# Feed forward in pairs of steps: a new order of chunks and of the lists of TensorE and ScalarE

### Which function is being tuned?

```python
D_MODEL = 1024
SEQ = 512
D_FF = 2816
CONV_WIDTH = 3

def conv_ffn(h, w_up, conv_w, conv_b, w_down):
    S_ = h.shape[1]
    gate, val = jnp.split(h @ w_up, 2, axis=-1)
    gp = jnp.pad(gate, ((0, 0), (CONV_WIDTH - 1, 0), (0, 0)))
    conv = conv_b
    for t in range(CONV_WIDTH):
        conv = conv + conv_w[t] * gp[:, t:t + S_]
    return (jax.nn.silu(conv) * val) @ w_down

# in reference():
        x = layer_norm(DEEPNORM_ALPHA * x + y, ln_g[i, 0], ln_b[i, 0])
        f = conv_ffn(x, ffn_w_up[i], ffn_conv_w[i], ffn_conv_b[i], ffn_w_down[i])
        x = layer_norm(DEEPNORM_ALPHA * x + f, ln_g[i, 1], ln_b[i, 1])
```

### Which lines change?

The chunks of the feed forward, and the lists of TensorE and ScalarE, are put in another order. Behind a start of three single steps, TensorE takes two values, two gates, two down products (of the pair before, shifted by LAG = 2) and two turns. The last pair (steps 9 and 10) has its turns between the remaining down products. The list of VectorE, the buffers and all instructions themselves stay as they are.

```diff
--- before.py
+++ after.py
@@ -78,11 +78,10 @@
     order += [("local", p) for p in range(PAIRS)]
     order += [("v", k) for k in range(KT)]
     order += [("out", p) for p in range(PAIRS)]
-    order += [("value", 0), ("value", 1), ("gate", 0)]
-    for c in range(1, UPS + LAG):
-        order += [("gate", c)] if c < UPS else []
-        order += [("value", c + 1)] if c + 1 < UPS else []
-        order += [("down", c - LAG)] if c >= LAG else []
+    order += [("value", 0), ("value", 1), ("value", 2), ("gate", 0), ("gate", 1), ("gate", 2), ("down", 0)]
+    for a in range(3, UPS, 2):
+        order += [("value", a), ("value", a + 1), ("gate", a), ("gate", a + 1), ("down", a - LAG), ("down", a + 1 - LAG)]
+    order += [("down", c) for c in range(UPS - LAG, UPS)]
     return order
 
 
@@ -934,16 +933,26 @@
             last.then_inc(x1_halo_turned, 1)
             value_up(2)
             gate_up(0)
-            for c in range(1, UPS):
-                gate_up(c)
-                turn_up(c - 1)
-                if 1 < c < UPS - 1:
-                    value_up(c + 1)
-                if LAG <= c < UPS - 1:
-                    down(c - LAG)
-            down(UPS - 3, [0])
+            gate_up(1)
+            turn_up(0)
+            gate_up(2)
+            down(0)
+            turn_up(1)
+            turn_up(2)
+            for a in range(3, UPS, 2):
+                value_up(a)
+                value_up(a + 1)
+                gate_up(a)
+                gate_up(a + 1)
+                if a + 1 < UPS - 1:
+                    down(a - LAG)
+                    down(a + 1 - LAG)
+                    turn_up(a)
+                    turn_up(a + 1)
+            turn_up(UPS - 2)
+            down(UPS - 4)
             turn_up(UPS - 1)
-            down(UPS - 3, [1])
+            down(UPS - 3)
             down(UPS - 2)
             down_last()
 
@@ -1132,16 +1141,25 @@
             store_value(0)
             high_halo()
             store_value(1)
-            for c in range(UPS):
-                store_gate(c)
-                if c + SPLITS < UPS:
-                    high_half(gate0 + c + SPLITS, 0)
-                if 1 <= c < UPS - 1:
-                    store_value(c + 1)
-                if c + SPLITS < UPS:
-                    high_half(gate0 + c + SPLITS, 1)
-                if c >= 1:
-                    gate(c - 1)
+            store_gate(0)
+            high(gate0 + SPLITS)
+            store_gate(1)
+            high_half(gate0 + 1 + SPLITS, 0)
+            store_value(2)
+            high_half(gate0 + 1 + SPLITS, 1)
+            gate(0)
+            store_gate(2)
+            high(gate0 + 2 + SPLITS)
+            for a in range(3, UPS, 2):
+                gate(a - 2)
+                store_value(a)
+                store_value(a + 1)
+                gate(a - 1)
+                for c in (a, a + 1):
+                    store_gate(c)
+                    if c + SPLITS < UPS:
+                        high(gate0 + c + SPLITS)
+            gate(UPS - 2)
             gate(UPS - 1)
             sc.wait_ge(final_ready, 1)
             sc.dma_start(out[:, S:], z[OWN:, :]).then_inc(stored, 16)
```

### What did one profiled run look like?

One profiled execution on the slowest core, in us unless ns is written; L12 is line 12 of the kernel. 1 busy time (PEld: TensorE's weight loads), 2 busy tenths in 40 slices (PEclk: granted clock), 3 DMA queues, 4 the chain that ended last, 5 costly groups with the idle time before them and its releaser, 6 DMA issues.

```text
span 334.3 us, 6479 instructions; the slowest of 8 cores (330.7 to 334.3 us)
## 1 busy us (share of the span) xinstructions
PE 319.4 (96%) x2737; PEld 263.9 (79%) x2737; DVE 198.7 (59%) x353; ACT 114.8 (34%) x224; POOL 84.0 (25%) x53
## 2 busy tenths in 40 slices
PE   3969999999999999999999999999999999999992
PEld 3949977878788878888889988888658977888651
DVE  0244456896886985998598652212446785556244
ACT  1102534344215614251533742212710754333110
POOL 0010453276636393466622000000010000000001
PEclk9997999999999999999999999999999999999998
DMA  7999999999972617082519899999999999998001
GB/s 164 311 311 326 335 330 324 332 339 330 344 217 113 189 64 251 2 251 55 199 47 296 294 314 319 344 341 345 324 370 294 331 336 338 350 326 310 4 2 31
DMA packets 13292, 84.45 MB, mean 253 GB/s; under 512 B 1616, under 2 KB 2384, under 8 KB 4048
## 3 DMA queue, kind: packets, MB, share of 16 engines
q1 hardware_dynamic: 13184, 83.91, 76.0%
q10 hardware_dynamic: 80, 0.13, 0.1%
HBM read 83.77 MB, written 0.26 MB: 251 GB/s over the span
## 4 chain that ended last, share of the span: by engine, by line
PE 68%; issue 23%; DMA 5%; SPq 2%; DVE 1%; POOL 0%; POOLq 0%; ACT 0%; DVEq 0%
PE bank L585 9%; PE bank L586 9%; PE bank L587 9%; DMA ring<-in_w 5%; PE bank L733 5%; PE bank L569 4%; PE bank L599 3%; PE bank L741 2%; PE bank L675 2%; PE bank L676 2%; PE bank L677 2%; PE bank L609 2%; PE bank L608 2%; PE bank L610 2%; PE bank L812 2%
## 5 line engine op out<-in xcount | busy, mean ns | idle before, releaser
L1157 DVE TENSOR_TENSOR ring_low<-ring,wh 128x1024 fp32r<-128x1024 f32 x34 | 56.4, 1692 | 23.1 <-ACT wh L979 22.9
L979 ACT ACTIVATE wh<-ring 128x1024 fp32r<-128x1024 f32 x50 | 50.3, 1048 | 8.1 <-DMA ring<-in_w 5.6
L585 PE MATMUL bank<-inputs,wh 128*128 128x512 f32 x128 | 51.5, 402 | 0.0
L586 PE MATMUL bank<-inputs,wh 128*128 128x512 f32 x128 | 50.6, 396 | 0.0
L587 PE MATMUL bank<-inputs,ring_low 128*128 128x512 f32 x128 | 50.6, 396 | 0.0
L1451 POOL TENSOR_TENSOR ring_low<-ring,wh 128x1024 fp32r<-128x1024 f32 x16 | 45.4, 2856 | 10.8 <-ACT wh L979 10.8
L1465 POOL TENSOR_TENSOR krot<-krot 128x512 f32<-128x512 f32 x16 | 24.9, 1554 | 44.0 <-DVE krot L1187 44.0
L585 PEld LDWEIGHTS bank<-inputs,wh 128*128 128x128 f32 x128 | 24.0, 188 | 6.2 <-issue 0.8
L587 PEld LDWEIGHTS bank<-inputs,ring_low 128*128 128x128 f32 x128 | 24.0, 188 | 5.8
L1002 ACT ACTIVATE p<-p,stats 128x128 f32<-128x128 f32 (+1 forms) x24 | 9.9, 413 | 53.9 <-DVE stats L1220 53.9
L586 PEld LDWEIGHTS bank<-inputs,wh 128*128 128x128 f32 x128 | 24.1, 188 | 5.2
(11 more groups left out here) (187 smaller groups left out, 633.9 us busy)
## 6 DMA issues: line engine op xcount, KB each, us to landing
ring<-in_w SPq DMA_DIRECT2D x52, 1024.0 KB, 17.2
later<-in_w SPq DMA_DIRECT2D x18, 1024.0 KB, 16.5
xnat<-in_xnat SPq DMA_DIRECT2D x1, 2048.0 KB, 17.0
norms<-in_norms SPq DMA_DIRECT2D x1, 1921.0 KB, 13.5
xrest<-in_xt SPq DMA_DIRECT2D x2, 632.0 KB, 24.9
ring<-in_first SPq DMA_DIRECT2D x4, 256.0 KB, 6.2
ring<-in_w SPq DMA_DIRECT2D x2, 512.0 KB, 9.0
later<-in_w SPq DMA_DIRECT2D x2, 512.0 KB, 25.7
```

What stands on the lines that cost most here:

```text
L585: mm(o, high[:, k, cs], inputs[:, :, 0, k, :], start=k == 0, stop=False)
L586: mm(o, high[:, k, cs], inputs[:, :, 1, k, :], start=False, stop=False)
L979: act_(wh[m % SPLITS][:, hs], slot(n)[:, hs], ACT.Copy).then_inc(high_ready, 1)
L1157: tt(slot_low(n)[:, hs], slot(n)[:, hs], wh[m % SPLITS][:, hs].bitcast(F32), ALU.subtract).then_inc(low_dve, 1)
```

### How long did it take before?

| | us |
|---|---|
| time before, median of 2 runs (lowest, highest) | 334.75 (334.38, 335.12) |
| profiled execution, its own time | 336.45 |
| its span, slowest core (all cores) | 334.3 (330.7 to 334.3) |
| PE busy, of the span | 319.4 (96%) |
| DVE busy | 198.7 (59%) |
| ACT busy | 114.8 (34%) |
| DMA moved | 84.45 MB, mean 253 GB/s |

### Did it help?

The edit hardly moved the run time (+0.38%).

| | before | after |
|---|---|---|
| median of all timed executions, us | 335.47 | 336.80 |
| ratio, undisturbed executions (95% interval) | | 1.0038 (1.0024 to 1.0052) |
| span of the slowest core in the profiled execution, us | 334.3 | 334.3 |
| median span of the cores, die 0 and die 1, us | 331.9, 331.7 | 333.0, 333.8 |

In some executions of the kernels the cores of a die show a lower granted clock and the time is 12 us longer or more; the ratios and the mean spans leave these out and take the others, called undisturbed.

The account below looks back on a forecast made before the run. The prediction took TensorE, busy for all 10 us of a 10 us feed-forward stretch, to set the time. It summed 334.75 + 1.5 (start) - 0.3 (end) - 0.4 (switches) = 335.5 us, range 333.4 to 338.0.

Parts of the forecast that it names:

- The start: Start of the feed forward: TensorE waits about 1.5 us at down 0 for the hidden tile of step 0.
- The switches between kinds of products: TensorE in the feed forward: four pairs halve the switches between kinds of products, an estimated 0.4 us less.
- The end: End of the feed forward: one more down product behind gate 10 covers about 0.3 us that TensorE loses at weight loads.
- The steady pairs: Steady feed forward: taps and silus fit in over 6 us; a pair's second hidden tile comes 1.5 us before its down product.
- The late chunk: Gate 9 moves one chunk back; with ScalarE's stores behind the wait, two pairs may lose 2 us each: about 339 us.

### Why was the prediction right on the time, and which of its terms was off?

**The main cause.** The kernel takes 1.3 us more (ratio 1.0038, 1.0024 to 1.0052) because TensorE now takes the first down product straight behind the third gate product, and stands still for 1.42 us until the first hidden tile is there. With the pairs kept, and only the turn and the value product put back ahead of that down product, the ratio was 0.9993 (0.9966 to 1.0020) and the wait was gone; with the early down product alone, in the old single steps, it was 1.0033 (1.0015 to 1.0050) with the same wait of 1.42 us. The full change itself, measured again beside these two, had a ratio of 1.0013 (0.9989 to 1.0037), which alone could not be told from no change. The mean span of all cores tells it more sharply: 330.95 us before, 330.75 with the pairs and the old start, 332.56 with the early down product alone, 332.16 with the full change.

**The start: right.** The prediction put the wait for the first hidden tile at 1.5 us. Measured were 1.42 us of idle. Behind the third gate product, the down product starts 1.60 us later than the turn did that stood there before: 266.42 - 261.78 = 4.64 us behind turn 0, against 266.10 - 263.06 = 3.04. What the hidden tile waits for is mostly ScalarE: the first silu stands at the end of a list of a gate copy, the high part of half a weight chunk, a value copy, another half, and then the one table load, 1.28 us. With that load moved into an idle time of ScalarE the wait fell to 0.61 us on the one core that was read; whether the kernel's time falls with it is not shown. The Trainium skill, page "ScalarE: Activation LUTs", section "What ACT_TABLE_LOAD costs", states 1283 ns for the load, and the trace agrees (1.28). The same section of the Trainium skill adds about 1380 ns of drain, 2.66 us for the whole switch. No such time shows here: the copy before the load ends at 264.42, the load runs from 264.44 and the silu starts at 265.73, 1.31 us in all. With the load moved away the silu started 2.54 us behind turn 0 in place of 3.95, so 1.41 us sooner. Here the measurement decides.

**The switches between kinds of products: the term that was mis-sized.** The prediction gave 0.4 us back for fewer switches, from a first gate matmul that shows 0.33 us in place of 0.28, with small costs beside it. Measured is 13.61 us for a pair against 13.63 for two steps, so less than 0.1 us for all pairs together. Half of the changes are gone, but the products have new neighbours as well. Before, then after:

```profile
293.35 0.29 PE L896 MATMUL bank<-ident,gv 68*128 68x68 f32 x2
293.67 1.97 PE L885 MATMUL bank<-ring,x1own 128*64 128x128 f32 x32
295.47 1.89 PE L907 MATMUL bank<-later,hid 128*64 128x512 f32 x8
297.29 0.34 PE L867 MATMUL bank<-wh,x1h 128*68 128x256 f32 x1
```

```profile
286.16 0.34 PE L866 MATMUL bank<-wh,x1h 128*68 128x256 f32 x1
291.93 3.65 PE L906 MATMUL bank<-ring,hid 128*64 128x512 f32 x16
295.52 0.34 PE L895 MATMUL bank<-ident,gv 68*128 68x68 f32 x2
```

From start to start, two down products take 295.52 - 291.93 = 3.59 us, against 2 x 1.82 before, and two turns 0.61 against 2 x 0.32: 0.08 us won. Two values take 286.16 - 282.52 = 3.64 against 2 x 1.80, and two gates 291.93 - 286.16 = 5.77 against 2 x 2.87: 0.07 us lost. The saving of one kind of change was counted, and the price of the new ones was not.

**The end: right in kind, smaller than said.** The weight loads' waits at the end of the kernel before were read as 0.3 us of TensorE's time:

```profile
321.94 0.20 PEld L896 LDWEIGHTS bank<-ident,gv 68*128 68x128 f32 x2 [0.81 <-ACT gv L1118]
...
323.27 0.20 PEld L907 LDWEIGHTS bank<-later,hid 128*64 128x64 f32 x4 [0.76 <-DVE hid L1408]
...
324.71 0.14 PEld L923 LDWEIGHTS bank<-later,hid 128*64 128x64 f32 x2 [0.38 <-DVE hid L1408]
```

From the turn of step 9 to the last down product it took 325.04 - 320.60 = 4.44 us before. After, it is 325.14 - 319.07 = 6.07 with one more down product in it. Charged at the 1.82 us that it took in a steady step before, that leaves 4.25: 0.19 us won.

**The steady pairs: right.** The prediction had TensorE reach the second down product of a pair some 1.5 us after its hidden tile. The profile after shows it in the last full pair:

```profile
305.34 0.28 DVE L1426 TENSOR_TENSOR hid<-cv,bank 128x128 f32<-128x128 f32 x1
...
307.31 1.89 PE L906 MATMUL bank<-ring,hid 128*64 128x512 f32 x8
```

The tile is ready at 305.62, the product starts at 307.31, 1.7 us later. VectorE's list stayed in single steps while the other two went to pairs, and still it was that much ahead.

**The late chunk: it came, and cost nothing.** The prediction's way to 339 us was that ScalarE would be held up by a gate chunk that is now fetched one place later. ScalarE did wait, 2.93 us, where its only wait for a chunk in the feed forward was 1.11 before, but nothing that stood behind the wait in its list was needed soon: the copies of that pair's gates were ahead of it, and the held silu was needed by a product of the next pair only.

**The sum.** Forecast: 1.5 - 0.3 - 0.4 = 0.8 us, to 335.5. Measured by the ratio: 1.3 us (0.8 to 1.7). Measured in the trace, from turn 0 to the last down product: 63.36 - 61.98 = 1.38 us, which is 1.60 - 0.19 - 0.03, with 0.03 left for the pairs. How the 0.22 us divides between end and pairs hangs on the price of the moved down product (at 1.75 us, as in a row of two at the end, it is 0.12 and 0.10); the two together do not. Nor is their worth the same beside another start: with the early down product in single steps the stretch took 63.77 us, 0.41 more than with the pairs, and with the pairs and the old start 61.87, 0.11 less than before. The forecast gave them 0.7. The direction and the cause held; the two gains were given too much.

### What carries over to other kernels?

When a product is moved forward in a list, look up when its input is ready in the profile of before, and put that beside the time at which the engine will come there: the difference is the wait, to 0.1 us here. Look at the first turn of a pipeline with care, since it has a one-time cost (here a table load) and has not yet the distance of the steady state. An engine that is busy all the time gains from a new order only what shortens the distance from the start of a product to the start of the next. Count the changes of kind that the new order adds as well as those that it takes away, and do not take a long wait of weight loads for a loss of the same size.

### What did the runs show of the hardware?

The switch to the silu's table cost 1.3 us in ScalarE's list, the load itself and no more, and the copies behind it needed no second load. TensorE's pace was the same to 0.2% whether its list changed from one kind of product to another 4 times in a step or 4 times in two steps (13.63 against 13.61 us for two steps); between f32 and fp32r products these are 2 changes in a step and 2 in two steps. From the last gate matmul to the next product it was 0.12 us where a turn came next before (293.23 to 293.35) and 0.21 us where a down product comes next now (291.72 to 291.93).
